# Second attention with turned value products, and the order of expert loads, slots and the overflow gather

## What was changed

- Second attention: the causal mask is added to the forget term by GpSimd, in a bias tile for each head of a pair (two sets), and the diagonal part is reset after use, so the identity matmuls go. Probabilities are divided by their sum before they are turned, by GpSimd for the first two query tiles and by ScalarE for the last two. Turned probabilities of a whole head pair are kept, and the value product gives channels by tokens, the two heads in the two 64-column halves of TensorE; so the 16 transposes of the output go. The first scores are issued ahead of the last value tile of the tokens, and the four products of the first gate chunk are issued within and right after the loop.
- Expert weights: the third place (first stage) and places 4 and 5 (second stage) are loaded when the tensors that lay there have been read, no longer when the first gather has landed. In the second stage one load goes ahead of a wait.
- The slot of a token within an expert is numbered backwards in every second group of 16.
- The overflow gather is issued after expert 24's result instead of expert 28's.

The renamed semaphores are left out, and most of the lines removed from the functions of the second attention, which stand above.

```diff
@@ -1862,10 +1862,11 @@
                 add_rows(pool, m, rowdst[:, expert(e):expert(e) + 1], yb[:, e % 4, :]).then_inc(S(f"yadd{m}_{e % NG}"), 16)
                 if e % 2 == 1 and e // 2 + 4 < NE // 2:
                     gather(e // 2 + 4)
-                if e == NE - 4:
+                if e == NE - 8:
                     pool.wait_ge(S(f"planned{m}"), since(f"planned{m}") + 1)
                     pool.wait_ge(S(f"xturned{m}"), since(f"xturned{m}") + NE // 2 - 3)
                     over_gather(pool, m, rowtok[:, NE // 2:NE // 2 + 1])
+                if e == NE - 4:
                     add_rows(pool, m, rowdst[:, NE + NOV:NE + NOV + 1], yb[:, 0, :]).then_inc(S(f"over{m}_store"), 16)
         def added(pool, m):
             for g in range(NG):
@@ -1911,11 +1912,14 @@
                 for e in range(2):
                     load_up(e)
                     load_down(e)
+                load_up(2)
                 sp.wait_ge(S("w_used1"), since("w_used1") + 21)
-                for e in range(2, 4):
-                    load_up(e)
-                    load_down(e)
-            sp.wait_ge(S(f"xg{m}_0"), since(f"xg{m}_0") + 16)
+                load_down(2)
+                load_up(3)
+                load_down(3)
+            sp.wait_ge(S(f"logits{m}"), since(f"logits{m}") + T)
+            sp.wait_ge(S(f"n{m}_turned"), since(f"n{m}_turned") + T)
+            sp.wait_ge(S(f"hmid{m}"), since(f"hmid{m}") + 16 * T)
             for e in range(places * 2 // 3, places):
                 load_up(e)
                 if places == 3:
@@ -2378,10 +2382,17 @@
         q2 = wk_(6144, 4, SEQ)
         k2 = wk_(10240, 4, SEQ)
         Fb = xf_(0, H2, SEQ)
-        o2 = wk_(2048, T, 512)
+        prf = lambda j: (junk2 if j % 4 < 2 else spare[:, 5248:6272])[:, (j % 2) * 512:(j % 2) * 512 + 512]
+        bias2 = lambda hp, m: wk_(8192 + 1024 * (hp % 2) + 512 * m, SEQ)
+
+        def pTf(hp, m):
+
+            if hp % 2:
+                return ring[:, 0 if m else 3, 2048:4096]
+            return work[:, 2048 + 1920 * m:3968 + 1920 * m]
+
         oT = sp_(1024, 4, SEQ)
         causal = sp_(5120, P)
-        pT2 = lambda i: spare[:, 7168 + (i % 2) * 512:7680 + (i % 2) * 512]
         qstat = sb("qstat", [P, 3 * 64])
         halves64 = sb("halves64", [P, 64])
         fmid = nc.dram_tensor("fmid", [H2, SEQ], F32).ap()
@@ -2426,6 +2437,11 @@
             for t in range(T):
                 if t == 0:
                     arrived(pe, "v")
+                if t == T - 1:
+                    for eng in ("act", "dve"):
+                        pe.wait_ge(S(f"fox_placed_{eng}"), 4)
+                    fox_scores(pe, 0)
+                    fox_scores(pe, 2)
                 tokens(2, "v", t)
                 if t == 0:
                     pe.wait_ge(S("fox_sum"), since("fox_sum") + 8)
@@ -2440,7 +2456,7 @@
             nc.scalar.activation(fbuf[0:H2, 1, :], fbuf[0:H2, 1, :], ACT.Exp, scale=-1.0).then_inc(S("lf_exp"), 1)
             act.wait_ge(S("lf_exp"), 1)
             nc.scalar.activation(fbuf[0:H2, 1, :], fbuf[0:H2, 1, :], ACT.Ln, bias=1.0).then_inc(S("lf_ln"), 1)
-            for g in range(12):
+            for g in range(11):
                 act.wait_ge(S("fox_sum"), since("fox_sum") + g + 1)
                 if g < 8:
                     if g >= 2:
@@ -2524,123 +2540,170 @@

         N2 = H2 * T

+        def fox_scores(pe, i):
+            if i >= 4:
+                pe.wait_ge(S("f2_masked"), since("f2_masked") + i - 2)
+            for m in range(2):
+                h, t = head1(i + m)
+                r = slice(64 * m, 64 * m + 64)
+                n = (t + 1) * P
+                nc.tensor.matmul(ps[:, (i + m) % 4, 0:n], q2[r, h // 2, t * P:t * P + P], k2[r, h // 2, 0:n],
+                                 start=True, stop=True).then_inc(S("f2_scores"), 1)
+
         def fox_pe(pe):
-            pe.wait_ge(S("causal_in"), 16)
-            for eng in ("act", "dve"):
...
-                j = i - 2
+            for i in range(2, N2 + 6):
+                j = i - 4
                 if 0 <= j < N2:
-                    t = head1(j)[1]
                     if j == 0:
-                        pe.wait_ge(S("fox_out"), since("fox_out") + 12)
-                    pe.wait_ge(S("f2_probs"), since("f2_probs") + j + 1)
+                        pe.wait_ge(S("fox_out"), since("fox_out") + 11)
+                        pe.wait_ge(S("fox_sum"), since("fox_sum") + 12)
+                        pe.sem_inc(S("w_used1"), 1)
+                    if by_pool(j):
+                        pe.wait_ge(S("f2_norm_pool"), pool_count(j) + 1)
+                    else:
+                        pe.wait_ge(S("f2_norm"), j - pool_count(j) + 1)
                     if j >= 2:
                         pe.wait_ge(S("f2_pT"), since("f2_pT") + j - 1)
-                    for c in range(t + 1):
-                        last = nc.tensor.transpose(ps[:, 4 + j % 2, c * P:c * P + P], pr(j)[:, c * P:c * P + P],
+                    for c in range(head1(j)[1] + 1):
+                        last = nc.tensor.transpose(ps[:, 4 + j % 2, c * P:c * P + P], prf(j)[:, c * P:c * P + P],
                                                    ident[:, :])
                     last.then_inc(S("f2_turned"), 1)
-                j = i - 3
-                if j >= 0:
...
-                last.then_inc(S("f2_oturned"), 1)
+                if i % 2 == 0 and i + 2 < N2:
+                    fox_scores(pe, i + 2)
+                if i in (N2 + 1, N2 + 4):
+                    mix_first(pe, (i - N2) // 4)
+                if i == 13:
+                    pe.wait_ge(S("fox_out"), since("fox_out") + 12)
+                if i >= 13 and (i - 13) % 8 == 0:
+                    hp = (i - 13) // 8
+                    pe.wait_ge(S("f2_pT"), since("f2_pT") + 8 * hp + 8)
+                    if hp >= 2:
+                        pe.wait_ge(S("f2_out"), since("f2_out") + hp - 1)
+                    for c in range(T):
+                        for m in range(2):
+                            last = nc.tensor.matmul(ps[64 * m:64 * m + 64, 6 + hp % 2, c * P:SEQ],
+                                                    v2[:, c, (2 * hp + m) * 64:(2 * hp + m) * 64 + 64],
+                                                    pTf(hp, m)[:, 512 * c:384 * c + 512], start=c == 0, stop=c == T - 1)
+                    last.then_inc(S("f2_pv"), 1)
+            for i in (2, 3):
+                mix_first(pe, i)
+
+        def by_pool(j):
+
+            return j % 8 < 4
+
+        def pool_count(j):
+
+            return 4 * (j // 8) + min(j % 8, 4)
+
+        def bias_count(i):
+
+            hp, t, m = i // 8, i % 8 // 2, i % 2
+            if t == 0:
+                return 2 * hp + m + 1 if hp < 2 else 4 + 8 * (hp - 2) + 6 + m + 1
+            return 4 + 8 * min(hp, 2) + 6 * max(hp - 2, 0) + 2 * (t - 1) + m + 1
+
+        def fox_pool(pool):
+
+            def build(hp, m):
+                nc.gpsimd.tensor_tensor(bias2(hp, m).rearrange("p (t n) -> p t n", t=T),
+                                        Fb[:, 2 * hp + m, :].rearrange("p (t n) -> p t n", t=T),
+                                        causal.unsqueeze(1).to_broadcast([P, T, P]), ALU.add).then_inc(S("f2_bias"), 1)
+
+            pool.wait_ge(S("F_in"), 16)
+            pool.wait_ge(S("causal_in"), 16)
+            pool.wait_ge(S("glu_done"), NU)
+            for hp in range(2):
+                for m in range(2):
+                    build(hp, m)
+            for hp in range(H2 // 2):
+                for k in range(8):
+                    i, t, m = 8 * hp + k, k // 2, k % 2
+                    pool.wait_ge(S("f2_masked"), since("f2_masked") + i + 1)
+                    if t < T - 1:
+                        nc.gpsimd.tensor_copy(bias2(hp, m)[:, t * P:t * P + P], Fb[:, 2 * hp + m, t * P:t * P + P]
+                                              ).then_inc(S("f2_bias"), 1)
+                    elif hp + 2 < H2 // 2:
+                        build(hp + 2, m)
+                    j = i - 1
+                    if k and by_pool(j):
+                        n = (j % 8 // 2 + 1) * P
+                        pool.wait_ge(S("f2_rden"), since("f2_rden") + j + 1)
+                        nc.gpsimd.tensor_scalar(prf(j)[:, 0:n], prf(j)[:, 0:n], rden[:, j:j + 1], None, ALU.mult
+                                                ).then_inc(S("f2_norm_pool"), 1)

         def fox_dve(dve):
-            dve.wait_ge(S("F_in"), 16)
-            for i in range(N2 + 2):
+            for i in range(N2 + 8):
                 if i < N2:
-                    h, t = head1(i)
+                    hp, t, m = i // 8, i % 8 // 2, i % 2
                     n = (t + 1) * P
                     dve.wait_ge(S("f2_scores"), since("f2_scores") + i + 1)
+                    dve.wait_ge(S("f2_bias"), bias_count(i))
                     if i >= 2:
                         dve.wait_ge(S("f2_probs"), since("f2_probs") + i - 1)
```

(115 more changed lines are left out.)

7 lines of the change are left out of this document (2 added, 5 removed).

## The program it belongs to

```python
# second attention: 8 heads of 64, sequence 512
log_f = log_sigmoid(f_logit); cum = cumsum(log_f, axis=1)
logits = q @ k.T / sqrt(64) + cum[..., :, None] - cum[:, :, None, :]
logits = where(key position <= query position, logits, -1e30)
o = softmax(logits) @ v
...
mixed = sigmoid(g_attn) * (y_attn @ w_proj_attn) + sigmoid(g_ssm) * (y_ssm @ w_proj_ssm)
x = x + mixed @ w_out
...
# both mixtures of experts, for each token's top two experts e
y += gate[e] * ((silu(xt @ w1[e]) * (xt @ w3[e])) @ w2[e])
```

## The kernel as it stood

| | us |
|---|---|
| median of 3 runs | 1939.67 |
| lowest, highest | 1931.63, 1944.18 |
| the profiled execution's own time | 1940.19 |
| its span in the trace | 1938.3 |
| TensorE busy | 1657.2 (85%) |
| VectorE busy | 503.6 (26%) |
| ScalarE busy | 327.0 (17%) |
| GpSimd busy | 375.5 (19%) |

### One profiled run, no edit

How to read it: one execution, slowest core, us unless ns; L and a number is a source line. 1 busy time by engine, 2 the same in 40 slices (tenths; PEclk the granted TensorE clock), 3 DMA queues, 4 the chain that set the end, 5 groups by cost and what they waited for, 6 DMA issues and landing times.

```text
span 1938.3 us, 18659 instructions
## 1 busy us (share of the span) xinstructions
PE 1657.2 (85%) x7098; PEld 809.9 (42%) x7098; DVE 503.6 (26%) x1200; ACT 327.0 (17%) x705; POOL 375.5 (19%) x357
## 2 busy tenths in 40 slices
PE   4999889989897988777787759899999997988775
PEld 2444447434545332322222225545644444544332
DVE  3466666020315210100000021613300015311110
ACT  2001552020412000000000020313400012111111
POOL 0011552974011011111111110010001001232222
PEclk9999999989997999999999969999999997999998
DMA  8112103430653999999999854940031235999992
GB/s 285 65 44 87 66 1 130 160 112 22 226 200 143 412 414 420 419 417 418 417 419 416 314 204 113 256 107 33 1 78 56 84 156 223 402 398 404 402 398 96
DMA packets 101670, 436.96 MB, mean 225 GB/s; under 512 B 15608, under 2 KB 23448, under 8 KB 75344
## 3 DMA queue, kind: packets, MB, share of 16 engines
q1 hardware_dynamic: 59136, 299.22, 40.6%
q10 hardware_dynamic: 23984, 105.80, 13.3%
q0 software_dynamic: 18464, 30.76, 6.0%
HBM read 414.19 MB, written 40.91 MB: 235 GB/s over the span
## 4 chain that ended last, share of the span: by engine, by line
PE 54%; DMA 29%; DVE 6%; POOL 4%; ACT 3%; issue 3%; SPq 1%; ACTq 0%; POOLq 0%; DVEq 0%
PE ps L255 27%; DMA ring<-in_w 18%; PE ps L1711 8%; DMA ring<-in_w_expert_up 7%; PE ps L1294 5%; DMA work<-hmid,rowtok 2%; PE ps L1727 2%; PE ps L2192 2%; PE ps L721 1%; PE ps L706 1%; PE ps L1320 1%; PE ps L680 1%; DMA ring<-in_positions 1%; POOL ring L1054 1%; POOL ring L1055 1%
## 5 line engine op out<-in xcount | busy, mean ns | idle before, releaser
L1711 PE MATMUL ps<-ring,work 128*64 128x256 f32 (+1 forms) x1472 | 273.8, 530 | 75.0 <-DMA ring<-in_w 41.6
L255 PE MATMUL ps<-kept,ring 128*128 128x512 f32 x640 | 280.7, 598 | 2.5 <-DVE kept L1349 1.3
L1711 PEld LDWEIGHTS ps<-ring,work 128*64 128x64 f32 x1472 | 113.2, 150 | 239.4 <-issue 120.1
L255 PEld LDWEIGHTS ps<-kept,ring 128*128 128x128 f32 x640 | 122.2, 192 | 156.6 <-issue 154.0
L1829 DVE TENSOR_TENSOR work<-work,ps 128x256 f32<-128x256 f32 (+1 forms) x64 | 22.7, 355 | 627.5 <-ACT work L1788 606.8
L1727 PE MATMUL ps<-ring,work 128*64 128x512 f32 x544 | 129.3, 610 | 27.2 <-issue 26.2
L1711 PE MATMUL ps<-kept,work 128*64 128x512 f32 (+1 forms) x640 | 120.1, 533 | 28.4 <-DMA kept<-in_w 17.9
L1875 POOL DMA_INDIRECT hres<-work,rowdst x33 | 51.7, 1567 | 433.6 <-ACT work L1798 433.3
L255 PE MATMUL ps<-ring,kept 128*128 128x512 f32 (+1 forms) x320 | 124.7, 550 | 0.3 <-PE ps L255 0.3
L1294 PE MATMUL ps<-ring,kept 128*128 128x512 f32 x256 | 114.8, 603 | 1.7 <-ACTq L239 1.4
L1788 ACT ACTIVATE work<-ps 128x256 f32<-128x256 f32 (+1 forms) x64 | 21.2, 331 | 456.9 <-PE ps L1711 456.9
(11 more groups left out here) (449 smaller groups left out, 1877.3 us busy)
## 6 DMA issues: line engine op xcount, KB each, us to landing
ring<-in_w SPq DMA_DIRECT2D x46, 2048.0 KB, 30.3
kept<-in_w SPq DMA_DIRECT2D x21, 2048.0 KB, 30.1
ring<-in_w ACTq DMA_DIRECT2D x20, 2048.0 KB, 22.6
ring<-in_w_in SPq DMA_DIRECT2D x13, 2048.0 KB, 14.8
ring<-in_w_expert_gate SPq DMA_DIRECT2D x24, 1024.0 KB, 33.8
ring<-in_w_expert_up SPq DMA_DIRECT2D x24, 1024.0 KB, 40.5
kept<-in_w ACTq DMA_DIRECT2D x9, 2048.0 KB, 25.6
ring<-in_w_expert_down ACTq DMA_DIRECT2D x18, 1024.0 KB, 29.2
```

What stands on the lines that cost most here:

```text
L255: last = nc.tensor.matmul(out_, l, r, start=i == 0, stop=i == len(pairs) - 1)
L1711: last = nc.tensor.matmul(ps[64 * hf:64 * hf + 64, bank, 0:ff].rearrange("p (w n) -> p w n", w=2), xT[:, k, :], up[:, :, k * ff + hf * hw: ...
```

## A guess before measuring

TensorE was taken to bound the second attention and DMA the second expert stage. Savings of 14 (attention) + 5 (second expert stage) + 6 (end) + 3 (slots) = 28 us gave 1912 us, range 1896 to 1930.

## Measured

New time over old: 0.9891, so faster.

The changed kernel takes 1915.57 us (median of 4 runs, 1914.65 to 1917.10), the kernel before 1936.47 us over its first 4 runs (1931.63 to 1944.18): ratio 0.9891, 95% interval [0.9868, 0.9913], 20.9 us less. That is 1.1%, with 0.9 to 1.3% inside the interval. In its later 15 runs beside the experiments the kernel before had a median of 1935.0 us, and of 1936.95 us in 7 runs beside the last two. The profiled executions are 24.2 us apart in span (1938.3 and 1914.1), and about 5 us of that are not the change's. The trace of before was 1.3 us behind already when its first dense products began (35.50 us, and 34.16 after). It lost 2.8 us more in the first attention, which the change leaves alone, where the granted clock was lower for a while.

The account below looks back on a forecast made before the run.

Parts of the forecast that it names:

- 14 us for the attention: Second attention: shorter loop, earlier start and a gate product filling part of the tail together save 14 us.
- 5 for the second expert stage: Second expert stage: weight loads moved earlier, into stretches with spare DMA rate, save 5 of a possible 11 us.
- 6 for the end: End of the kernel: the overflow gather, 9.41 us on the chain, leaves it, saving 6 us.
- 3 for the slots: Both expert stages: evened slots spare the fullest DMA engine a little, 3 us, a guess no row prices.
- TensorE bounds the attention: Second attention: TensorE is the limit, busy 51.25 of 52 us, against VectorE's 30.45 and ScalarE's 29.72.
- About 31 us of work: Second attention: without mask matmuls and about half the value products, TensorE needs about 31 us for the same 32 steps.
- The loop takes 40 us: Second attention's loop: 40 us rather than TensorE's 31, as VectorE, ScalarE and GpSimd also hold it.
- it starts some 7 us sooner: Second attention's loop starts some 7 us sooner, as first scores precede the last of two value tiles (13.75 us).
- GpSimd in the loop: Second attention: GpSimd resets masks and normalises short tiles; at worst over 2 us a step, attention 65 us or more.
- the first gather will then queue behind weights: Second expert stage: earlier weight loads delay the first gather, one reason only 5 of 11 us were counted.
- First expert stage, 0 us: First expert stage: third place starts loading early but is then held by its first product, so 0 us gained.
- the overflow blocks' own weights come next: End of the kernel: once the overflow gather is off the chain, the overflow blocks' weights set the time; gain 6 us.

Follow-up runs that it names:

- beside the last two: Two experiments on the changed kernel: second attention's 32 probability normalisations left out, 1892.71 us; GpSimd's 24 mask resets left out, 1914.46 us.

## Review

### Why the prediction was right in sign and range, and 7 us too high in its gain

The time moved from 1936.47 to 1915.57 us, 20.9 us, where 28 were forecast, taken from 1939.67; the 1912 us of the forecast lie 3.6 below the time. The main cause is shown by taking parts back. The second attention and the earlier expert loads carry nearly all of it, in about equal parts: with the attention alone changed the kernel took 1926.91 us (8.1 us below the kernel before, and 9.9 us in the stage by the traces), and the changed kernel with its expert loads issued late took 1925.80 us (10.2 us above the changed kernel, 9.0 us in the second expert stage by the traces). These two kernels differ by the slot order and the overflow gather, and are only 1.1 us apart.

That the total came out inside the range is in part luck. The forecast had 14 us for the attention, 5 for the second expert stage, 6 for the end and 3 for the slots; the traces show 9.9, 7.3, about 2 and none, so one term too small made up for a part of three that were too large. The other 5 us between the two traces lie ahead of the expert stages, in code that the change leaves alone.

**TensorE bounds the attention, and the mask and half of the value products go: right. About 31 us of work: too low.** TensorE was busy 51.25 of 52 us. The mask matmuls (11.4 us) are gone and the value products fell from 23.9 to 9.4 us. For the same 32 steps TensorE now needs 34.6 us: 30.60 in the loop, and 4.0 in the first scores, the last transposes and the last value products, which lie outside it. The forecast's own rows would give 27.9 us (51.25 less 11.4 and half of 23.9). A group's busy time can't be taken off like that: the groups of the loop before add up to some 62 us, as matmuls of different groups overlap in the trace, and TensorE was busy 51.3.

Each of the value products had computed 128 columns for a head of 64. The Trainium skill, page TensorEngine Tiling (Array Packing), section When to Use Tiling, names this move: where the streamed operand has 64 columns or fewer, swap it with the stationary one and tile the columns in two. This trace agrees: the eight products of a pair of heads take 2.37 us together. The fall, to 0.39 of what it was, is more than the halving of the forecast. The products also stream up to 512 columns at once now, where they streamed 128. The gate products, 512 columns wide, take 0.86 ns a column (16 records in 7.03 us), the old value products 1.17 ns (160 records of 128 columns in 23.9 us). So width may have brought some 6 of the 14.5 us, which is an estimate; no run separates it from the pairing.

**The loop takes 40 us: right (39.45), but with 4.0 us of its work outside it. The 14 us were too many by 4.** The forecast joined 12 us from a shorter loop, 7 from an earlier start and a gate product that fills the tail to 14, and named nothing that takes the difference off. The step that failed is "it starts some 7 us sooner". The first scores do go out 7 us sooner, but TensorE then works through the last value tile, in order, and issues no further scores. VectorE did four short tiles and sat idle for 4.92 us until that tile was over. VectorE's timeline in the changed kernel shows it:

```profile
1327.57 0.16 DVE L2650 RECIPROCAL rden<-den 128x1 f32<-128x1 f32 x1 [0.26 <-ACT ring L2671]
1332.66 0.56 DVE L2644 CUSTOM_DVE_ANT_0 junk<-ps,work 128x384 f32<-128x384 f32 x1 [4.92 <-PE ps L2550]
```

The sum that holds is this. The loop went from 52.1 us (1336.0 to 1388.1) to 39.45, which is 12.7 less. The turning of the output went, 1.7 less. The scores placed ahead of the value tile cost 0.9, and the last eight transposes and the last value products, now behind the loop, cost 3.4. That leaves 10.1 us, against 9.9 measured. The gate product did fill the tail: TensorE has no idle time in the 30.74 us after the loop.

**GpSimd in the loop: partly right.** No engine is full in the 39.45 us (TensorE 30.60, ScalarE 27.52, VectorE 27.01, GpSimd 20.68), and TensorE's 8.85 us of idle time look like those of a ring of engines waiting for each other. ScalarE, forecast at 32 us, was busy 31.4 us from the first scores to the end of the loop (3.84 of them ahead of it). With the normalisations left out the stretch lost 3.0 us, and 5.85 us of idle time stayed. With GpSimd's mask resets left out the one head pair at full clock kept 11.06 us. The 5.85 us were not tried by themselves. The trace shows TensorE's transposes waiting for VectorE's copies of the ones before (7.4 us), VectorE's reciprocals waiting for ScalarE's exponentials (11.2 us), and the exponentials for transposes (8.8 us).

**Second expert stage bound by DMA, 5 of 11 us from earlier loads: right mechanism, too small.** The stretch from first to last regular product fell from 245.8 us to 238.5. It was 247.4 with the attention alone changed and 247.5 with only the loads put back. Some 3.6 MB more had moved before the stage's first product (32.7 MB against 29.1 from the second gate product on), which is 9 us at 400 GB/s. The step that failed is "the first gather will then queue behind weights". TensorE waited 6.24 us for that gather before and 6.71 after, so little of the 7 to 9 us was given back there. It waited 6.93 us with the attention alone changed, where the loads are late, so the 0.5 us need not be theirs. In the stretches read here both stages moved 394 to 416 GB/s before and after, with a DMA share of 1.01 to 1.03; the rate did not change, the bytes left to move did. The Trainium skill, page Perfetto Trace Analysis, section Roofline, puts the bound of one core's 16 DMA engines at about 435 GB/s together. The rates here lie below it.

**First expert stage, 0 us: about right.** There the first gather did suffer (TensorE waited 9.4 us for it, 5.9 before, and 6.0 with the loads put back), and this ate what the earlier bytes brought: from first to last regular product the stage took 478.7 us before and 476.7 after. From the first transposes beside the projection ahead of that stage (581.61 before, 576.54 after) to its last regular product (1111.21 and 1106.57) it was 529.6 and 530.0 us. The runs scatter more than that: the other traces with early loads have 526.3 to 528.5 us, and those with late loads 528.4 and 529.3.

**The overflow gather leaves the chain, 6 us: the gather did leave it, and brought 2 at most.** The step that failed took 9.41 us from the chain of waits as time that could be had. That chain follows GpSimd's gather, but TensorE was at work on the last experts beside it until 1903.9 us, and waited only 2.05 us:

```profile
1905.99 1.09 PE L1702 MATMUL ps<-ident,work 128*128 128x128 f32 x8 [2.05 <-DMA work<-hmid,rowtok]
```

With the gather issued late again the wait was 1.60 us, and the tail 2.3 us longer than in the changed kernel. Of these, 2.0 us are the two overflow products, which ran at a granted clock of 0.70, not 1.00; with the attention alone changed, and so the gather late, there was no wait, the clock was 1.00 and the tail 0.8 us shorter than the changed kernel's. The forecast that the overflow blocks' own weights come next was right, but it is 0.83 us of waiting for them.

**The evened slots, 3 us: not seen.** With straight slots the kernel took 1917.14 us, ratio 0.9915 [0.9897, 0.9933] against 0.9891 [0.9868, 0.9913], and the second stage 238.2 us against 238.5.

### What to carry to other kernels

A stage that moves the same bytes at a steady rate, as the second expert stage here (394 to 401 GB/s before and after), is shortened by bytes moved before it begins: look for the stretch ahead of it where DMA is idle, and for the wait that really protects the buffer, which may be passed much earlier than the one that was written. A long DMA on the chain that ended last is not worth its own length: what it can bring is near the idle time of the engine that it feeds (2.05 us here, for 9.41 on the chain), so read that engine's own wait, and its clock beside it. And where an in-order engine is given work ahead of a long job, count only what its readers can do before that job ends.

### What the runs showed that was not expected

A stage that no edit touches can move by as much as the effect looked for. In the first attention of the kernel before the granted clock was 0.86 from 265 to 280 us, where the changed kernel had 1.00, and that cost 2.8 us. It is not a matter of the kernel: of the eight traces five had a clock of 0.81 to 0.86 there (before, the attention alone, the loads put back, the gather put back, the resets left out), and three had 1.00. From one of the attention's value products to the next (L721) the five took 18.5 us and the three 15.7, whatever the edit. Runs of the kernel before spread over 12.6 us in one set (1931.63 to 1944.18), those of the changed kernel over 2.5 us. Why the clock fell in some runs, and whether the spread comes from it, stays open. For effects of 2 to 4 us the length of one stage between two of its own instructions, read with its clock, told more than the medians did.
